# Output and down projection once for four token tiles, in quarters of 256 features, in a hybrid encoder layer on eight cores

## What was changed

Output and down projection of a block run once over all four token tiles, in four quarters n of 256 features. One bank holds two accumulators of 256 columns, the two tiles of a pair; both pairs are worked on in turn with each weight tile.

- Weights are laid out in quarters. A WF tile holds four k chunks of 256 columns, still 2 KB a partition (`w_len`: the sixth down tile has only two). A block reads 8 output and 24 down tiles (22 in bytes) in place of 16 and 44. Casts and the tiles of E follow the same order.
- Each matmul has 256 moving columns: 128 output and 352 down matmuls per block in place of 64 and 176 with 512.
- The residuals of tiles 0 and 1 stay in XM from the output projection through to `y`; only their first two rows go to `xm_s`, for E. Tiles 2 and 3 lie in the first part of HT (`XHH`) during the output projection, are stored to `xm_s` and loaded back into XN2T (`XYY`) for the down projection, when XN2T is no longer read.
- All four tiles are normalised after the last quarter, with three buffers `NF` (XNF and the two GF) in place of one.
- The first output matmul waits for all of OT, where before only the second chunk did.
- H waits, for features j below 8, for the stores of tiles 2 and 3 and their scaling.

```diff
-    w_dn_d = din("w_dn", [2, 128, NPAIR, 512])
-    w_out_d = din("w_out", [2, 128, 8, 512])
+    w_dn_d = din("w_dn", [4, 128, NPAIR, 256])
+    w_out_d = din("w_out", [4, 128, 8, 256])
...
+    XHH = HT[:].rearrange("p a s -> p (a s)")[:, 0:4096].bitcast(F32).rearrange("p (a n) -> p a n", a=2)
+    XYY = XN2T[:].rearrange("p a s -> p (a s)").bitcast(F32).rearrange("p (a n) -> p a n", a=2)
+    NF = [XNF[:], GF[0][:].bitcast(BF16), GF[1][:].bitcast(BF16)]
...
     def F_sp(q):
         for i, x in enumerate(WFL):
...
+            if (kind, a, c) == ("o", 0, 0):
+                for s in range(4):
+                    t = 4 * (2 * k + 1) + s
+                    if s < 2:
+                        if k:
+                            q.wait_ge(*W_y.at(k - 1, s))
+                        else:
+                            q.wait_ge(*D_dve.at("xn"))
                     else:
-                        q.wait_ge(*D_dve.at("xn"))
+                        q.wait_ge(*(F_pe.at("wf", WFI[k - 1, "d", 3, 5]) if k else D_pe.at("uk", 3)))
+                    q.e.dma_start(out=x_res(s), in_=xp[t * 128:(t + 1) * 128, :]).then_inc(*L_xm.mark(k, "o", s))
                     yield f_pri(*x) - 0.02
+            if (kind, a, c) == ("d", 0, 0):
+                for s in (2, 3):
+                    q.wait_ge(*F_pe.at("wf", WFI[k, "u", NPAIR - 1, 1]))
+                    q.wait_ge(*F_pool.at("halo", k))
                     q.wait_ge(*W_xm.at(k, s))
+                    q.e.dma_start(out=y_res(s), in_=xm_s[k * 512 + s * 128:k * 512 + (s + 1) * 128, :]
+                                  ).then_inc(*L_xm.mark(k, "d", s))
                     yield f_pri(*x) - 0.02
             if i >= 5:
                 q.wait_ge(*F_pe.at("wf", i - 5))
...
     def Fs_sp(q):
         for k in range(NOWN):
-            for s in range(4):
+            for s in (0, 2, 3):
+                n = 128 if s else 2
+                q.wait_ge(*F_dve.at("xo", k, 3, s // 2))
+                q.e.dma_start(out=xm_s[k * 512 + s * 128:k * 512 + s * 128 + n, :], in_=x_res(s)[0:n, :]
                               ).then_inc(*W_xm.mark(k, s))
...
     def F_mm(q):
         for k in range(NOWN):
             o = ANY if k == NOWN - 1 else ONE
-            q.wait_ge(*A_dve.at("ot", k, 2))
+            q.wait_ge(*A_dve.at("ot", k, 3))
             q.wait_ge(*R_dve.at("cat", 4 * (2 * k + 1) + 3))
+            for n in range(4):
+                for c in range(2):
+                    w = WFI[k, "o", n, c]
+                    q.wait_ge(*L_wf.at(w))
+                    for pr in range(2):
+                        if c == 0:
+                            p = banks.take(q, ("o", k, n, pr), o, [(F_dve, ("xo", k, n, pr))])
+                        else:
+                            p = banks.of("o", k, n, pr)
+                        for x in range(4):
+                            for s in (2 * pr, 2 * pr + 1):
+                                tk = slice(s * 128, (s + 1) * 128)
+                                lhs = CATR[k % 2][:, x, tk] if c else OT[:, x, tk]
+                                i = q.e.matmul(PS[p][:, s % 2 * 256:s % 2 * 256 + 256], lhs,
+                                               WF[w % 5][:, x * 256:(x + 1) * 256], start=(c, x, s % 2) == (0, 0, 0),
+                                               stop=(c, x) == (1, 3), skip_group_check=True)
...
+            for n in range(4):
+                for c in range(6):
+                    w = WFI[k, "d", n, c]
+                    js = range(4 * c, min(4 * c + 4, NPAIR))
+                    q.wait_ge(*L_wf.at(w))
+                    q.wait_ge(*G_dve.at("h", k, js[-1]))
+                    for pr in range(2):
...
+                        for j in js:
+                            for s in (2 * pr, 2 * pr + 1):
+                                i = q.e.matmul(PS[p][:, s % 2 * 256:s % 2 * 256 + 256], HT[:, j, s * 128:(s + 1) * 128],
+                                               WF[w % 5][:, j % 4 * 256:j % 4 * 256 + 256], start=(j, s % 2) == (0, 0),
+                                               stop=j == NPAIR - 1, skip_group_check=True)
...
     def H_vec(q):
         for k, j in UPS:
-            q.wait_ge(*(F_pe.at("wf", WFI[k - 1, "d", 1, 1, 10]) if k else D_pe.at("uk", 3)))
+            q.wait_ge(*(F_pe.at("wf", WFI[k - 1, "d", 3, 5]) if k else D_pe.at("uk", 3)))
+            if j < 8:
+                q.wait_ge(*W_xm.at(k, 2 + j // 4))
+                q.wait_ge(*F_dve.at("xf", k, 2 + j // 4))
```

More of the change, by code:

```diff
@@ L137, in op, with matmul @@
         return o
-    def matmul(self, out, lhsT, rhs, start, stop):
+    def matmul(self, out, lhsT, rhs, start, stop, skip_group_check=False):
         return self.op(max(0.06, nfree(rhs) / 2400.0 + 0.003), 0.17)
@@ L392, in build_program @@
     XT = [sb("XT%d" % i, [128, D], F32) for i in range(2)]
-    XM = [sb("XM%d" % i, [128, D], F32) for i in range(2)]
+    XMM = sb("XMM", [128, 2, D], F32)
+    XM = [XMM[:, i, :] for i in range(2)]
     XNP = [sb("XNP%d" % i, [128, D], BF16) for i in range(2)]
@@ L575, in C_vec @@
         yield -9.0
[L577 removed]
+    CASTS = ([("o", n_, c_) for n_ in range(4) for c_ in range(2)] +
              [("u", j_, s_) for j_ in range(NPAIR) for s_ in range(2)] +
[L579 removed]
+             [("d", n_, c_) for n_ in range(4) for c_ in range(6)])
     def w_tile(kind, a, c, out, up, down):
@@ L583, in w_tile, with w_len @@
             return up[a, c].rearrange("p k n -> p (k n)")
-        return (out if kind == "o" else down)[a, :, 2 * c:2 * c + 2, :].rearrange("p a n -> p (a n)")
+        return (out if kind == "o" else down)[a, :, 4 * c:min(4 * c + 4, 22), :].rearrange("p a n -> p (a n)")
+    def w_len(kind, c):
+        return 512 if (kind, c) == ("d", 5) else 1024
     def W_gp(q):
@@ L1751, in F_vec @@
+            for s in range(5):
+                if s < 4:
                     q.wait_ge(*F_pool.at("r", k, s))
-                    q.e.tensor_scalar(out=XNF[:], in0=XM[s % 2][:], scalar1=STF[:, s:s + 1], scalar2=None,
+                    q.e.tensor_scalar(out=NF[s % 3], in0=x_res(s), scalar1=STF[:, s:s + 1], scalar2=None,
                                       op0=ALU.mult).then_inc(*F_dve.mark("xf", k, s))
-                    yield f_pri(k, "o", pr, 1, 3)
-                    q.wait_ge(*F_pe.at("ft", k, s))
+                    yield f_pri(k, "o", 3, 1)
+                if s:
+                    u = s - 1
+                    q.wait_ge(*F_pe.at("ft", k, u))
@@ L1779, in F_mm @@
+            for s in range(4):
+                q.wait_ge(*F_pool.at("yr", k, s))
+                q.e.scalar_tensor_tensor(out=y_res(s), in0=y_res(s), scalar=STF[:, s:s + 1], in1=GFIN[:],
+                                         op0=ALU.mult, op1=ALU.mult).then_inc(*F_dve.mark("y", k, s))
+                yield f_pri(k, "d", 3, 5)
     def F_mm(q):
@@ new lines, in F_mm @@
+            for n in range(4):
+                for c in range(2):
+                    w = WFI[k, "o", n, c]
+                    q.wait_ge(*L_wf.at(w))
+                    for pr in range(2):
+                        if c == 0:
[9 more added lines that the diff above has]
+                                               stop=(c, x) == (1, 3), skip_group_check=True)
+                        if pr:
+                            i.then_inc(*F_pe.mark("wf", w))
+                        elif c:
+                            i.then_inc(*F_pe.mark("o0", k, n))
+                        yield f_pri(k, "o", n, c)
@@ L1812, in F_mm @@
+            for s in range(4):
+                q.wait_ge(*F_dve.at("xf", k, s))
+                p = banks.take(q, ("ft", k, s), o, [(F_dve, ("x2", k, s))])
+                for c in range(8):
+                    i = q.e.transpose(PSB[p][:, c * 128:(c + 1) * 128], NF[s % 3][:, c * 128:(c + 1) * 128], IDB[:, :])
+                i.then_inc(*F_pe.mark("ft", k, s))
+                yield f_pri(k, "o", 3, 1)
             q.wait_ge(*F_dve.at("x2", k, 3))
@@ L2178, in E_vec @@
         q.wait_ge(*L_xd.at(1))
-        for n in range(2):
-            ns = slice(n * 512, (n + 1) * 512)
-            q.wait_ge(*E_pe.at("w", WEI["o", n, 3]))
-            q.e.tensor_tensor(out=XD[0:ND, ns], in0=PS[banks.of("eo", n)][:ND, :], in1=XD[0:ND, ns],
+        for n in range(4):
+            ns = slice(n * 256, (n + 1) * 256)
+            q.wait_ge(*E_pe.at("w", WEI["o", n, 1]))
+            q.e.tensor_tensor(out=XD[0:ND, ns], in0=PS[banks.of("eo", n)][:ND, 0:256], in1=XD[0:ND, ns],
                               op=ALU.add).then_inc(*E_dve.mark("eo", n))
@@ L2248, in E_vec @@
             q.wait_ge(*L_xf.at(k))
-        for n in range(2):
-            ns = slice(n * 512, (n + 1) * 512)
-            q.wait_ge(*E_pe.at("w", WEI["d", n, 10]))
-            q.e.tensor_tensor(out=XD[0:ND, ns], in0=PS[banks.of("ed", n)][:ND, :], in1=XD[0:ND, ns],
+        for n in range(4):
+            ns = slice(n * 256, (n + 1) * 256)
+            q.wait_ge(*E_pe.at("w", WEI["d", n, 5]))
```

(1 more changed line is left out.)

271 lines of the change are left out of this document (105 added, 166 removed).

## What the kernel has to compute

```python
x = x + jnp.concatenate([o_mla, o_rg], axis=-1) @ w_out          # 1024 -> 1024
up = rmsnorm(x, norm_ffn_g) @ w_ffn_up                           # 1024 -> 2*2816
upc, new_ff_buf = causal_dwconv(up, ff_buf, w_ffn_conv, b_ffn_conv)
x = x + (jax.nn.gelu(upc[..., :FF_DIM]) * upc[..., FF_DIM:]) @ w_ffn_down   # 2816 -> 1024
y = rmsnorm(x, final_norm_g)
```

## Baseline

| | us |
|---|---|
| median of 3 runs | 3225.49 (3222.85 to 3564.43) |
| the profiled execution | 3208.65 |
| its span (slowest core, core 2) | 3207.6 |
| spans of the eight cores | 3187.6 to 3207.6 |
| mean granted TensorE clock, all cores | 0.941 to 0.947 |

### Profiler output for the unedited kernel

The page is one execution under the profiler, slowest core; times in us unless marked ns, Lnnn a source line. Parts: engine busy times, 40 slices in busy tenths (PEclk is TensorE's granted clock), DMA queues, the critical chain, the costliest instruction groups (busy, mean ns, idle before and its releaser), DMA issues.

```text
span 3207.6 us, 54166 instructions; the slowest of 8 cores (3187.6 to 3207.6 us)
## 1 busy us (share of the span) xinstructions
PE 2663.3 (83%) x13539; PEld 1247.2 (39%) x13804; DVE 1965.8 (61%) x3203; ACT 2166.7 (68%) x3204; POOL 713.8 (22%) x1366
## 2 busy tenths in 40 slices
PE   3354668888898899989998999999997899995665
PEld 1222333444344444444444444444443344442332
DVE  3455569967876696568756665556653355513992
ACT  2354467757776877688867897699975788862441
POOL 5303232312221231122213111111201022100331
PEclk7777789999999999999998999999999999997898
DMA  9977775577567856786677556785557866675456
GB/s 167 154 126 129 144 174 151 159 230 216 169 191 212 246 147 188 215 229 183 181 225 213 165 151 189 215 247 157 167 154 187 235 149 155 184 203 183 146 167 209
DMA packets 379242, 586.48 MB, mean 183 GB/s; under 512 B 118288, under 2 KB 143696, under 8 KB 378240
## 3 DMA queue, kind: packets, MB, share of 16 engines
q1 hardware_dynamic: 361232, 554.06, 60.3%
q0 software_dynamic: 17712, 28.94, 7.4%
HBM read 546.69 MB, written 86.59 MB: 197 GB/s over the span
## 4 chain that ended last, share of the span: by engine, by line
PE 60%; DMA 10%; ACT 9%; issue 9%; DVE 7%; POOL 3%; SPq 1%; DVEq 0%; ACTq 0%; POOLq 0%; another core or an unknown queue 0%
PE PSA L1819 14%; PE PSA L1838 8%; PE PSA L1625 6%; PE PSA L1626 6%; PE PSA L1558 6%; PE PSA L1559 6%; ACT PT L1569 4%; PE PSA L1797 3%; DMA XT<-xp 3%; PE PSA L1473 3%; DMA kn_s<-KP 2%; DMA WF<-wdn_s 1%; DMA WF<-wout_s 1%; PE PSA L975 1%; PE PSA L1498 1%
## 5 line engine op out<-in xcount | busy, mean ns | idle before, releaser
L1569 ACT ACTIVATE PT<-PSA 128x1024 bf16<-128x1024 f32 (+2 forms) x1152 | 1106.6, 989 | 407.1 <-PE PSA L1559 386.7
L1819 PE MATMUL PSA<-XN2T,WF 128*128 128x512 bf16 x2751 | 671.3, 386 | 50.5 <-ACT RA L2131 25.2
L1625 PE MATMUL PSA<-PT,VS 128*128 128x512 bf16 (+1 forms) x1096 | 413.8, 379 | 98.1 <-ACT PT L1569 87.9
L1558 PE MATMUL PSA<-QT,KX 128*128 128x512 bf16 (+1 forms) x1117 | 421.8, 379 | 33.6 <-ACT PT L1569 28.1
L1626 PE MATMUL PSA<-PT,VS 128*128 128x512 bf16 (+2 forms) x1138 | 422.9, 372 | 10.6 <-ACT PT L1569 6.4
L1559 PE MATMUL PSA<-QT,KX 128*128 128x512 bf16 (+2 forms) x1135 | 422.6, 373 | 8.6 <-DVE XNT L641 5.8
L1819 PEld LDWEIGHTS PSA<-XN2T,WF 128*128 128x128 bf16 x2816 | 274.0, 99 | 385.2 <-issue 84.4
L1907 POOL TENSOR_TENSOR ACB<-ACB,ACA 128x512 f32<-128x512 f32 x176 | 244.9, 1391 | 721.8 <-DVE ACB L1884 721.6
L1838 PE MATMUL PSA<-WF,HT 128*128 128x512 bf16 x1376 | 343.5, 384 | 40.5 <-DMA WF<-wdn_s 35.0
L1625 PEld LDWEIGHTS PSA<-PT,VS 128*128 128x128 bf16 x1152 | 113.0, 98 | 299.4 <-issue 210.5
L1838 PEld LDWEIGHTS PSA<-WF,HT 128*128 128x128 bf16 x1408 | 136.6, 99 | 204.9 <-issue 56.4
(11 more groups left out here) (289 smaller groups left out, 4097.9 us busy)
## 6 DMA issues: line engine op xcount, KB each, us to landing
WF<-wup_s SPq DMA_DIRECT2D x352, 256.0 KB, 2.8
WF<-wdn_s SPq DMA_DIRECT2D x352, 256.0 KB, 4.0
VS<-vs_s SPq DMA_DIRECT2D x288, 256.0 KB, 4.0
KX<-kn_s SPq DMA_DIRECT2D x288, 128.0 KB, 3.5
KX<-kr_s SPq DMA_DIRECT2D x288, 128.0 KB, 3.7
XT<-xp SPq DMA_DIRECT2D x64, 512.0 KB, 6.5
WF<-wout_s SPq DMA_DIRECT2D x128, 256.0 KB, 6.6
WR<-wrgx_s SPq DMA_DIRECT2D x68, 256.0 KB, 5.4
```

The costliest lines, as they stand in the source:

```text
L1558: q.e.matmul(PSP[p][:, 0:n0], KX[i % 3][:, tt * 128:(tt + 1) * 128], QT[:, h, l0:512], start=True, stop=True)
L1569: q.e.activation(out=PT[m % 3][:, 0:n0 + n1], in_=PSP[banks.of("s", k, h, u)][:, 0:n0 + n1], func=AF.Exp, scale=SCALE).then_inc(*A_act.mar ...
L1625: q.e.matmul(PS[a][:, l0:512], VS[i % 3][:, tt, :], PT[m % 3][:, 0:n0], start=u == 0, stop=False)
L1819: i = q.e.matmul(PS[p], WF[w % 5][:, c * 128:(c + 1) * 128], XN2T[:, c, :], start=c == 0, stop=c == 7)
```

## Expected

It took DMA to limit the start and TensorE to be busy in the middle, idling mostly in gaps between stages. Middle 29 plus end 27 made 56 us off, 3169 us on the median; range 3118 to 3222.

## On the chip

The kernel now needs 3.1% less time.

The changed kernel takes 3128.18 us in the median of four runs (3118.73 to 3505.87), before took 3225.74 us beside it. The ratio is 0.9691, with a 95% interval of 0.9661 to 0.9721. The profiled execution took 3130.21 us, 78.4 less than that of before. I had forecast 56 less, which made 3169 us on the median; the medians lie 98 us apart.

A forecast was written before the change was run, and what follows sets the result against it.

The forecast's parts named there:

- rival A: Rival: more is gained than counted, in gaps, stretches and end; 99 us less, 3126 us; chance 0.32.
- the pair gaps: Between first and second token pair of down and output projections: TensorE idles 34.5 and 26.2 us; both gaps go.
- the boundaries: Up to down, down to next output, and normalisation of four tiles: 8, 9 and 2 us lost.
- The 49 us for both gaps: In the middle, idle time falls from 60.7 to 11.4 us: 49 us saved (0 to 61).
- I count 3 us: Weight and residual traffic, 80 of 586 MB less, was seldom waited for: 3 us saved (0 to 17).
- Matmuls of 256 columns: Output and down projections: matmuls 109 ns apart, 2.6 ns more a pair, 5 us lost in all.
- The end, output: Last output projection: fourth normalised tile at 2949 instead of 2959.3 us; 10 us saved (0 to 20).
- The end, down: Last down projection: ends at 3167.5 instead of 3197.5 us, 30 less, 10 of them already had: 20 us saved.
- Four squares in a row: Behind the last down matmul, four squares of 1.25 us on ScalarE instead of two: 3 us lost.
- B: Rival: gaps only move, up to down and down to output growing 24 us each; 3212 us; chance 0.09.
- C: Rival: SP's in-order queue starves attention of K and V tiles, 9 us at 14 boundaries; 3295 us; chance 0.06.
- D: Rival: a quarter of each weight load shows, 25 ns on 3,840 short matmuls; 86 us lost, 3256 us; chance 0.03.

The follow-up runs named there:

- the buffer kernel: Before with residuals of tiles 2 and 3 kept apart, still two passes of 512 columns, weights read twice: 3139 us on chip A, ratio 0.9797 on C.
- the full dose: After with a DRAM to DRAM copy behind each output and down weight tile, 63 MB in all: 3171 us.
- the kernel with late residuals: After with residual loads issued behind the stage's first four weight tiles: 3112 us on chip A, ratio 0.9723 on C.
- the first experiment: Before with each 512-column matmul of the output and down projections split into two of 256: 3206 us against 3197.

## Looking back

### Why the prediction came out as it did

It was right in direction and in most of what goes away, and too small: 56 us forecast, 78.4 measured between the profiled executions and 98 between the medians. On the median the result, 3128 us, is 41 under my 3169 and 2 us from the 3126 of rival A, to which I had given 0.32. My likeliest class, within 2%, did not come. The stated range holds the result because it takes in most of A.

Between the two slowest cores attention's last matmul ends 53.5 us earlier (2904.4 to 2850.9), where I had 29, and what follows is 25 us shorter, where I had 27. That split depends on the cores. In the median of the eight cores of the same executions attention ends 47 us earlier (2896.1 to 2848.8) and the rest is 35 us shorter (305.4 to 270.7). So both sums were too small.

The terms of the middle, by the stage sums: the pair gaps' 60.7 us are gone (6 of them in block 0, before 550 us) and 17.5 us in the stretches too, 78 together, where I had 49 + 3. Against them stand 12.3 us more in the up projections, a term that I didn't have, and 12 us at the boundaries, where I had 19.

- **The down projection's pair gap is a matter of SP's queue: right, shown** by the buffer kernel, which keeps banks and passes and closes it. The output projection's gap is not shown to be: with the same buffers and two passes its idle time stays (39 us against 33). It went with fewer bytes (9 us with half of them) and the single pass (6 us in after).
- **The 49 us for both gaps** were too small by the stage sums, 60.7 us, but the 12 us between them are no gain: I left 11.4 us of idle time in the down and output stretches for the attention that moved; it moved into the up projections, at 12.3 us.
- **"I count 3 us" for the weight and residual traffic: this is the term that was mis-sized most.** Adding and removing bytes gave 23 us for 31 MB, 59 for 63 MB and about 43 to 52 for taking 61 MB away; after lies 24 us under the buffer kernel, in spite of the 9 us for its short matmuls. In the stage sums idle time of the stretches fell by 17.5 us (39.9 to 22.4), about the upper bound of 17 that I named and set aside; some of that may be before's missing records. My argument was that waits for weight tiles inside the stretches are rare. The waits listed are for the transfer that came last. That slower transfers shift many chains a little is my reading; no wait holds the loss. It is larger for its length in the end (16 of 258 us at the full dose) than in the middle (39 of 2304).
- **The boundaries cost less than forecast.** I had 8, 9 and 2 us lost. Up to down is 9.4 us long in the mean (forecast 12) and idles 3 us more than before (11.4 against 8.3), down to output 2.9 us more, output to up 5.7 more (11.0 in 99 us against 5.3 in 71): 12 against 19. The last is where the normalisation of four tiles shows, more than my 2 us. The first I had put down to the residual loads ahead of the tiles, and in the middle that is not what makes it, as the kernel with late residuals shows.
- **Matmuls of 256 columns: spacing right** at 0.109 us; the whole, 9 us, is not clear of my 5.
- **The end, output: forecast 10, gained 17.** Counted from the end of attention, the fourth normalised tile came 55 us later before (2959.3) and 38 after (2889.25), and so in the median of the cores. The first weight tile took 9.5 us from its issue, not 12, and ahead of it only the remaining y stores and x loads stood.
- **The end, down: forecast 20.** From the fourth normalised tile to the last matmul 12 us were gained between the slowest cores, 23 in the median of the eight. The first down matmul came 7.3 us behind the last up matmul, as forecast (7.5). For the stretch I had 47.5 us, and 48 to 50 it took on six cores. On core 7, the slowest, and on core 6 it took 56 and 55 us at a mean granted clock of 0.78 and 0.79, where the six had 0.94 to 0.96. Core 7's stretch, then core 3's:

```profile
3060.00:3116.00 56.00, 56.00 (x410) 46.70 (x410) 13.10 (x21) 3.88 (x8) 3.58 (x4) 0.78 0.55 169
...
3052.00:3100.00 48.00, 47.22 (x410) 41.52 (x410) 15.10 (x24) 5.70 (x11) 4.58 (x5) 0.96 0.64 198
```

- **Four squares in a row: right**, 3.3 us, from 10.1 to 13.4 us behind the last matmul.

The rivals: A (more comes) names most of what happened, half the stretches' idle gone, the gaps' whole and cheaper boundaries. It gave 99 us; measured are 78 in the profiled executions and 89 to 101 on the chips. It does not have the up projections' 12 us. B is refuted by the stage sums, since neither hole grew by 24 us. C did not occur: among after's waits of TensorE for DMA there is 0.6 us for VS and none for KX. D is refuted by the first experiment.

Of the marks that I named: the down projection in one stretch a block (74 to 108 us, I had said 85 to 95; in block 5 attention and projections run in it for 10 us), 192 issues of down tiles, 507 MB, no wait of 20 us in the end. Idle time from 550 us to the end of attention is 124.6 us where I said near 140, against 176 in before, of which the 221 missing records are a part.

### What to carry to other kernels

When a stage in an in-order DMA queue waits for its own output to be stored and its input to be loaded again, look for a buffer that is dead at that moment (here the gated products' and the normalised input's own). That, with 17 MB less of traffic, gave 58 to 65 of some 90 us without touching the matmuls. Don't price bytes by the waits that name their queue: halve or double them in a kernel that is otherwise the same, which takes one line. Look at all cores before a term is read from the slowest one: here its clock alone made the end 8 us longer. And measure a single pass in more than one tiling: with two banks more, and the order that followed from them, it took 80 us longer, for a cause that is not shown.

### What the runs showed of the hardware

- At a DMA share of 0.60 in the middle, bytes still cost time: 23 us for copies of 31 MB, 59 us for 63 MB (0.7 and 0.9 us a MB, which is read and written), and 61 MB less of reads gave 43 to 52 us. The median landing of a 256 KB tile with a copy behind it went from 3.5 to 5.6 us.
- Matmuls of 256 columns with a weight load each run 0.109 us apart, the load of 100 ns hidden.
- In one execution of after, in the last down stretch, the mean granted clock was 0.78 and 0.79 on two cores and 0.94 to 0.96 on the other six, with TensorE busy in all or nearly all of it: 56 and 55 us in place of 48 to 50.
- The mean granted clock was 0.97 to 0.99 in the middle and 0.80 to 0.87 in the end of the executions shown, where the engine waits again and again; the first 16 output matmuls of after behind a wait of 9.2 us took 3.57 us, the third 16 took 1.91, at the higher level.
